# Order of the first transfer of x and place of two early weight splits in a float32r decoder layer on 8 cores

### What is the reference?

```python
D_MODEL, SEQ, DEC_BATCH, DEC_SEQ, D_FF = 2048, 512, 8, 4, 5632

def decoder_layer(x, pool_hist, conv_hist, start, attend, lp):
    B, L, _ = x.shape
    h = rmsnorm(x, lp['g_mix_pre'])
    proj = h @ lp['w_in']                       # 2048 -> 4096: pooling u, then q, k, v
    u = proj[..., :POOL_DIM]
    qkv = proj[..., POOL_DIM:].reshape(B, L, 3, N_HEADS, HEAD_DIM)
    pos = start + jnp.arange(L)
    q = rope(qkv[:, :, 0], pos).transpose(0, 2, 1, 3)
    k = rope(qkv[:, :, 1], pos).transpose(0, 2, 1, 3)
    v = qkv[:, :, 2].transpose(0, 2, 1, 3)
    pooled = pool_mix(u, pool_hist, start, lp['w_pool'], lp['pool_scale'])
    attn = attend(q, k, v).transpose(0, 2, 1, 3).reshape(B, L, ATTN_DIM)
    mix = jnp.concatenate([pooled.astype(x.dtype), attn.astype(x.dtype)], axis=-1) @ lp['w_out']
    x = x + rmsnorm(mix, lp['g_mix_post'])
    f, new_conv = conv_ffn(rmsnorm(x, lp['g_ffn_pre']), conv_hist, lp['w_gate'], lp['w_up'],
                           lp['conv_w'], lp['conv_b'], lp['w_down'])
    x = x + rmsnorm(f, lp['g_ffn_post'])
    new_pool = jnp.concatenate([pool_hist.astype(u.dtype), u], axis=1)[:, L:]
    return x, k, v, new_pool, new_conv
```

### Which lines change?

Three things are moved, and nothing is computed otherwise:

- The first transfer of all is x tile 0 alone (128 x 516 float32, 258 KB), with a semaphore of its own; weight pair 0 comes behind it and x tile 1 behind that. Later weight and x pairs keep their order.
- ScalarE and VectorE make h tile 0 ahead of the split of weight pair 0, not behind it.
- Weight pairs 4 and 5 are split between the h tiles (ahead of tiles 8 and 10), as pairs 1 to 3 are, and the loop over steps leaves them out.

```diff
--- before.py
+++ after.py
@@ -54,6 +54,7 @@
 
 RAW = 8
 RING = 4
+EARLY_SPLITS = RING + 2
 SQ = 7
 QUAD = 4
 QUADS = PAGES // QUAD
@@ -241,6 +242,7 @@
         w_slots |= {("kT", i): a_reg[:, i * 2 * NB:(i + 1) * 2 * NB] for i in range(4)}
         w_slots |= {("v", i): v_slots[:, i] for i in range(QUAD)}
         raw_in = {slot: sem("raw_in_%s%d" % slot) for slot in w_slots}
+        xT_first = sem("xT_first")
         xT_loaded = [sem(f"xT_loaded{i}") for i in range(8)]
         page_in = [[sem(f"page_in{z}_{i}") for i in range(QUAD)] for z in range(2)]
         hi_ready, lo_ready, pair_used, dec_used = (sem(n) for n in ("hi_ready", "lo_ready", "pair_used", "dec_used"))
@@ -483,12 +485,14 @@
                 sp.dma_start(conv_out[2:4, cols], g_sb[DL - 2:DL, c % 2]).then_inc(conv_stored[c % 2], 16)
 
             stored = 0
+            sp.dma_start(xT_in[:, 0], xT[:, 0]).then_inc(xT_first, 16)
             for s in range(PAIRS):
                 load(s)
 
-                if s < RAW:
-                    for m in (s,) if s < RAW - 1 else range(s, KT // 2):
-                        sp.dma_start(xT_in[:, 2 * m:2 * m + 2], xT[:, 2 * m:2 * m + 2]).then_inc(xT_loaded[m], 16)
+                if s == 0:
+                    sp.dma_start(xT_in[:, 1], xT[:, 1]).then_inc(xT_loaded[0], 16)
+                elif s < RAW:
+                    sp.dma_start(xT_in[:, 2 * s:2 * s + 2], xT[:, 2 * s:2 * s + 2]).then_inc(xT_loaded[s], 16)
                 if s == RAW - 1:
                     sp.dma_start(cst[:, :], consts).then_inc(const_in, 16)
                     sp.dma_start(tab[:, :], table).then_inc(tab_in, 16)
@@ -838,14 +842,17 @@
                 act.activation(squares[:, k % SQ], xT_in[:, k], ACT.Square).then_inc(sq_made, 1)
 
             for k in range(KT):
-                if k % 2 == 0:
-                    if k // 2 < RING:
-                        split_hi(k // 2)
-                    if k == 0:
-                        act.wait_ge(gpre_in, 16)
+                if k % 2 == 0 and k // 2 < EARLY_SPLITS and k > 0:
+                    split_hi(k // 2)
+                if k == 0:
+                    act.wait_ge(gpre_in, 16)
+                    act.wait_ge(xT_first, 16)
+                else:
                     act.wait_ge(xT_loaded[k // 2], 16)
                 act.activation(dec_x[:, k], xT_in[:, k, 0:DL], ACT.Copy, scale=gpre_sb[:, k:k + 1])
                 act.activation(hT[:, k, 0], xT_in[:, k], ACT.Copy, scale=gpre_sb[:, k:k + 1]).then_inc(h_hi_done, 1)
+                if k == 0:
+                    split_hi(0)
                 if k >= 3 and k % 2:
                     square(k - 3)
                     square(k - 2)
@@ -944,7 +951,8 @@
                         evict_kv(c)
                     else:
                         evict_own(c)
-                split_hi(s + RING)
+                if s + RING >= EARLY_SPLITS:
+                    split_hi(s + RING)
                 if c == 0 and i == 6:
                     act.wait_ge(var_ready, 1)
                     act.activation(root[:, :], var[:, :], ACT.Sqrt).then_inc(root_done, 1)
@@ -1095,13 +1103,15 @@
                     .then_inc(sq_added, 1)
 
             for k in range(KT):
-                if k % 2 == 0 and k // 2 < RING:
+                if k % 2 == 0 and k // 2 < EARLY_SPLITS and k > 0:
                     split_lo(k // 2)
                 if k == 0:
                     dve.wait_ge(gpre_in, 16)
                 dve.wait_ge(h_hi_done, k + 1)
                 dve.scalar_tensor_tensor(hT[:, k, 1], xT_in[:, k], gpre_sb[:, k:k + 1], hT[:, k, 0].bitcast(F32),
                                          ALU.mult, ALU.subtract).then_inc(h_ready, 1)
+                if k == 0:
+                    split_lo(0)
                 if k >= 5 and k % 2:
                     add_square(k - 5)
                     add_square(k - 4)
@@ -1243,7 +1253,8 @@
                     scale_head(0)
                 if i == 7 and IN_CHUNKS[c] in "kv":
                     evict_kv(c)
-                split_lo(s + RING)
+                if s + RING >= EARLY_SPLITS:
+                    split_lo(s + RING)
                 if c == 0 and i == 6:
                     src = result(dve, "row_sums")
                     dve.tensor_scalar(var[:, :], src[:, 0:5], 1.0 / D, EPS, ALU.mult, ALU.add).then_inc(free("row_sums"), 1)
```

### Where does the old version spend its time?

How to read it: one execution, slowest core, us unless ns; L and a number is a source line. 1 busy time by engine, 2 the same in 40 slices (tenths; PEclk the granted TensorE clock), 3 DMA queues, 4 the chain that set the end, 5 groups by cost and what they waited for, 6 DMA issues and landing times.

```text
span 773.6 us, 10057 instructions; the slowest of 8 cores (766.2 to 773.6 us)
## 1 busy us (share of the span) xinstructions
PE 727.8 (94%) x3604; PEld 473.7 (61%) x3604; DVE 550.8 (71%) x596; ACT 470.2 (61%) x597; POOL 172.8 (22%) x165
## 2 busy tenths in 40 slices
PE   4989999999969999999699999999999999999895
PEld 3667786777746767675455565665656556665452
DVE  4843338433463126778888999999898988999686
ACT  6812127533372123567687777777878777787664
POOL 0003208132105100000023431505133240505040
PEclk9999999999989999999899999999999999999998
DMA  8935537679767999789999999999999999999991
GB/s 259 292 115 145 176 112 218 216 247 334 231 208 223 329 330 304 240 235 324 331 328 325 326 326 325 326 319 341 323 332 327 329 325 328 329 328 315 336 328 58
DMA packets 59288, 215.43 MB, mean 278 GB/s; under 512 B 7069, under 2 KB 7069, under 8 KB 58902
## 3 DMA queue, kind: packets, MB, share of 16 engines
q1 hardware_dynamic: 53704, 194.49, 78.0%
q0 software_dynamic: 5392, 20.29, 8.2%
q10 hardware_dynamic: 144, 0.02, 0.0%
HBM read 213.43 MB, written 1.34 MB: 278 GB/s over the span
## 4 chain that ended last, share of the span: by engine, by line
PE 72%; DMA 8%; issue 8%; DVE 5%; ACT 2%; DVEq 2%; SPq 1%; POOLq 1%; ACTq 1%; POOL 0%
PE ps L516 21%; PE ps L518 21%; PE ps L517 21%; DVE w_lo L1081 3%; DMA region_a<-xT 3%; DMA h_reg<-pairs 3%; DMA region_k<-pairs 3%; PE ps L549 2%; ACT w_hi L828 1%; PE ps L607 1%; PE ps L638 1%; PE ps L679 1%; PE ps L747 1%; PE ps L760 1%; PE ps L782 1%
## 5 line engine op out<-in xcount | busy, mean ns | idle before, releaser
L1081 DVE TENSOR_TENSOR w_lo<-w_raw,w_hi 128x1024 fp32r<-128x1024 f32 x140 | 176.6, 1276 | 154.6 <-ACT w_hi L828 151.4
L828 ACT ACTIVATE w_hi<-w_raw 128x1024 fp32r<-128x1024 f32 x140 | 146.8, 1057 | 164.0 <-PE ps L518 140.3
L516 PE MATMUL ps<-w_hi,hT 128*128 128x512 f32 (+1 forms) x320 | 130.6, 408 | 21.9 <-DVE w_lo L1081 11.7
L516 PE MATMUL ps<-w_hi,h_hi 128*70 128x512 f32 x352 | 140.7, 400 | 7.9 <-DVE w_lo L1081 7.6
L518 PE MATMUL ps<-w_hi,h_lo 128*70 128x512 f32 x352 | 139.6, 397 | 0.0
L517 PE MATMUL ps<-w_lo,h_hi 128*70 128x512 f32 x352 | 139.2, 395 | 0.0
L518 PE MATMUL ps<-w_hi,hT 128*128 128x512 f32 (+1 forms) x320 | 127.8, 399 | 0.0
L517 PE MATMUL ps<-w_lo,hT 128*128 128x512 f32 (+1 forms) x320 | 127.8, 399 | 0.0
L1081 DVE TENSOR_TENSOR w_lo<-h_reg,w_hi 128x1024 fp32r<-128x1024 f32 x84 | 105.7, 1277 | 9.0 <-ACT w_hi L828 6.5
L828 ACT ACTIVATE w_hi<-h_reg 128x1024 fp32r<-128x1024 f32 x84 | 88.2, 1059 | 21.5 <-PE ps L518 19.2
L516 PEld LDWEIGHTS ps<-w_hi,hT 128*128 128x128 f32 (+1 forms) x320 | 58.8, 184 | 47.9 <-issue 17.9
(11 more groups left out here) (205 smaller groups left out, 876.2 us busy)
## 6 DMA issues: line engine op xcount, KB each, us to landing
w_raw<-pairs SPq DMA_DIRECT2D x140, 512.0 KB
h_reg<-pairs SPq DMA_DIRECT2D x84, 512.0 KB, 18.6
region_a<-pairs SPq DMA_DIRECT2D x64, 512.0 KB, 18.7
region_k<-pairs SPq DMA_DIRECT2D x40, 512.0 KB, 18.6
region_v<-pairs SPq DMA_DIRECT2D x32, 512.0 KB, 18.3
region_a<-xT SPq DMA_DIRECT2D x8, 516.0 KB, 15.0
wp<-w_pool POOLq DMA_DIRECT2D x1, 1024.0 KB, 8.5
cst<-consts SPq DMA_DIRECT2D x1, 807.0 KB, 22.8
```

The costliest lines, as they stand in the source:

```text
L516: pe.matmul(out, hi, w[0], start=first, stop=False)
L828: act.activation(w_hi[:, s % RING], slot, ACT.Copy).then_inc(hi_ready, 1)
L1081: dve.tensor_tensor(w_lo[:, s % RING], raw(s), w_hi[:, s % RING].bitcast(F32), ALU.subtract).then_inc(lo_ready, 1)
```

### How fast was the old version?

| | |
|---|---|
| time, median of 3 runs | 775.98 us (775.41 to 793.52) |
| the profiled execution's own time | 775.46 us |
| its span (slowest core, core 5) | 773.6 us |
| spans of the 8 cores | 766.2 to 773.6 us |
| granted TensorE clock, mean of each core | 0.979 to 0.987 |
| TensorE busy | 727.8 us (94%) |
| VectorE busy | 550.8 us (71%) |
| ScalarE busy | 470.2 us (61%) |
| DMA | 215.43 MB, mean 278 GB/s |

### Did it help?

The edit saved 1.0% of the run time.

With the change the kernel takes 766.9 us (median of 6 executions) against 775.78 us for the kernel before beside it. The ratio is 0.9895, 95% interval 0.9874 to 0.9915: faster by 7 to 10 us. On another chip it was later 769.97 us against 776.4 us, ratio 0.9917 (0.9898 to 0.9937). On a third chip one die ran at a lower clock in every execution of every kernel, the kernel before too (794.87 to 805.43 us), and on cores 4 to 7 the clock was low in parts of the first 40 us already, so of that chip only cores 0 to 3 up to 210 us are compared, with cores 0 to 3 of the two traces of the kernel before from the other chips.

The account below looks back on a forecast made before the run. TensorE's waits in the first 41 us were taken as the removable cost, with TensorE nearly throughout busy to 110 us and both TensorE and transfers full from 400 us. 1.6 + 3.8 + 1.5 = 6.9 us, less some tenths: 769.4 us (766 to 774.5).

Parts of the forecast that it names:

- The start: First matmul: with x ahead of the weights, TensorE starts near 8.6 us instead of 10.18 us, 1.6 us gained.
- the way to a slower kernel: Strongest opposing case: x ahead delays weights by 1.9 us, loaded VectorE and transfer-bound stage return the rest; 778 us, no own chance.
- The idle time ahead of weight pair 4: TensorE's 3.77 us wait from 37.36 us for pair 4's low half goes, with pairs 4 and 5 split early; 3.8 us.
- The second slow start: After the gap, matmuls 0.43 us apart until 44.8 us, then 0.23 to 0.24; some eight times 0.19, 1.5 us gained.
- That the lead lasts: After 41 us later transfers follow TensorE, so the whole later program should move forward; from 400 us both are full.
- The sum: Whole gain: 1.6 + 3.8 + 1.5 = 6.9 us, less some tenths for page-gather waits and unequal cores.

### Why was the prediction right, and which of its terms were off?

The kernel became faster by about one per cent, as predicted (769.4 us, 766 to 774.5; measured 766.9 and, on another chip, 770.0). The main cause is that TensorE no longer waits for the weight split that stood behind all h tiles: with only weight pairs 4 and 5 split between the h tiles, and nothing else changed, the kernel took 772.1 us against 776.4 us, and its gap ahead of pair 4 (2.5 us, median of cores) was gone. The x transfer in front brings the rest, 2.2 us more (770.0 us; the slowest execution with it, 770.9 us, was faster than the fastest without, 771.6 us). Put in front without the early splits, it gained at most 0.3 us at 67 us, because the gap took up the early start; what it does to the end by itself stays open.

**The start, predicted 1.6 us: right in mechanism, too small.** The forecast read core 5, which starts first of all eight (10.2 us; the others 10.4 to 12.2 us). The start came at 9.1 us in the median, where 8.6 us was forecast. The median core gained 2.3 us, core 5 itself 0.9 us. The first weight pair was split from 6.5 to 7.5 us on the eight cores, 6.7 us in the median (estimate 6.4 us). Before, it was split from 4.5 us on core 5 but from 4.5 to 6.6 us over the eight, median 5.4 us, so x in front delays the weights by 1.3 us in the median, and such a delay was what the prediction had named as the way to a slower kernel. It cost nothing, since before it was not the weights but x that came last: the releaser of the first matmul was the low half of h tile 0 before and is the low half of the weights now.

**The idle time ahead of weight pair 4, predicted 3.8 us: too large.** It was 3.77 us on core 5, but 1.7 to 3.8 us over the eight cores, median 2.5 us. Pair 4 starts at 40.4 to 42.9 us on every core of two traces, because its low half comes behind the last x tiles and the sum of squares on all of them. On core 5 the last x had landed by 32.7 us, six additions of squares ran from 35.3 to 39.9 us, and the low split of pair 4 behind them ended at 41.1 us. So a core that starts late waits less, and start and gap are one sum: 2.3 + 2.5 = 4.8 us at the median core, where 5.1 us were measured at 67 us. The run with the x transfer first but the splits left behind the h tiles shows it from the other side: TensorE started 1.6 to 2.2 us earlier, pair 4 0.3 to 0.6 us earlier, and at 67 us 0 to 0.3 us were left (medians of four cores, one trace).

**The second slow start, predicted 1.5 us: a matter of some cores.** After the gap the granted clock was below full speed on cores 0, 3 and 5 alone (0.95 in the mean from 36 to 70 us, 1.00 on the other five). In a second trace of the kernel before it was cores 0, 2 and 4, with gaps of 4.2, 2.6 and 2.5 us, while gaps of 2.7 and 2.9 us on other cores left the clock at 1.00. On a core that it does hit, the cost is as forecast: from the start of pair 4 to the decode products near 67 us, core 5 of the first trace took 27.1 us and core 1, at full clock, 25.6 us. At the lower of the two levels (1.2 GHz) matmuls of 512 columns stood 0.43 us apart, at the upper (2.4 GHz) 0.23 us. The Trainium skill, in "TensorE: Matmul & The Clock Gate", Part 1, gives 426.7 ns and 215.7 ns from start to start. The trace agrees on the first and is some 16 ns longer on the second.

**That the lead lasts: right.** At 210 us the median core was 5.0 us ahead, and 5.2 us in the traces of the other chip. The median core's whole span gained 4.6 us there (769.3 to 764.7 us over executions). The transfers fill the DMA engines from 400 us on, and still the lead was not given back: a chunk of the feed-forward stage takes 34.0 us in both kernels, and from 400 to 700 us TensorE is busy for 297.5 us on core 5 in both. In the traces of the first chip the lead did fall to 2.7 us near 348 us, where the clock was lower with the change (0.92 against 0.96 from 210 to 300 us on most cores); in those of the other chip it did not.

**The sum, 6.9 us less some tenths: near the measured 6.4 and 8.9 us, but partly by luck.** Worked out for the median core it would have been 5 us, so the sum was some 2 us too large there. The rest of the measured gain was in no term, and the two errors cancel. On the second chip 4.6 us came off the median core and 1.8 us off the distance from the median to the slowest core (774.3 - 769.3 = 5.0 us before, 767.9 - 764.7 = 3.2 us after), and the time is that of the slowest core. In the one pair of traces on the first chip it is otherwise: the median core's span fell by 9.8 us (772.3 to 762.5 us) and the slowest by 8.7 us, as half of the cores of the kernel before had a stall in their last chunk, told below. On the second chip, in the kernel before, some cores get a lower mean clock (0.973) than others, most of all from 300 to 345 us (0.85 on such a core, 0.96 on it with the change); with the change the lowest is 0.979. With the early splits alone the distance is 3.4 us, so it goes with the lead or with the missing gap and does not need the x transfer. The low clock is one stretch at half clock that begins near 300 us at a run of matmuls of 32 columns: 3.4 us long on most cores, 13.7 us on three cores of the kernel before. By these lengths such a core loses some 5 us against the others, an estimate. Why fewer cores lose clock 260 us behind the place of the change is not known. No run isolates it, and with 3 and 4 executions the 1.8 us is itself a rough figure, though the lowest clocks are gone from every one of them: 20 of 20 executions of the kernel before on the second chip had a core at 0.976 or less, none of the 12 with the early splits on both chips had one below 0.978.

**What the first pair of traces seemed to show and did not.** There the last chunk of the kernel before lost 4.7 to 6.6 us on four cores to late transfers (all eight at 327 to 329 GB/s), and the changed kernel ran at 331 to 332 GB/s. When both kernels and the early splits alone ran on one chip, all had 329 to 331 GB/s, and the kernel before lost at most 2 us there. The stall depends on the execution or the chip. It may be part of why the gain was 8.9 us on one chip and 6.4 us on the other, but the two intervals of the ratio overlap, so a difference is not shown. Nor did the stall alone make that trace slow: core 2, which lost 2.1 us there, ended at 773.5 us, 0.1 us before the slowest.

### What carries over to other kernels?

Ahead of a sum of saved waits, ask which event the later wait ends on. If it is a fixed one (here the work behind the last x tiles, which ended near 41 us whenever TensorE had begun), an earlier start only lengthens the later wait, until that too is taken away; so take the later one first. On eight cores read the term on all of them and not only on the slowest: the core of the page had the earliest start and the longest gap. And compare a late stage of two traces only after a second trace of the old kernel, for transfer rates and clocks there moved by as much as the gain.

### What did the hardware show that was not expected?

- The cost of a short TensorE gap beyond its own length was not set by its length alone: in one execution, gaps of 2.5 and 2.6 us were followed by the lower clock on two cores, gaps of 2.7 and 2.9 us on two others were not.
- TensorE lost clock with no idle time in the trace ahead of it. On the 40 cores of five traces the granted clock fell to half near 300 us, at a run of 32-column matmuls. On 33 cores it fell at most 0.8 us ahead of their end, or just behind it, and stayed low for 3.4 us (6.8 us on two of them). On the other 7 it fell 1.1 to 4.5 us ahead of their end and stayed low for 10.2 to 13.7 us: 4 of 16 cores of the kernel before, 1 of 16 with the change, 2 of 8 with the early splits alone. One core of another chip broke this pattern: it fell 4.1 us ahead and stayed low for 6.8 us.
- Over the eight cores of one execution of the kernel before, mean granted clocks ran from 0.973 to 0.989 and spans with them. In 20 executions of the kernel before, cores with a clock of 0.970 to 0.9745 took 774.1 us in the mean and cores above 0.9865 took 765.7 us, nearly the size of the whole gain.
